# Attention scores from high and low parts in three single-pass matmuls, in a two-layer hybrid encoder

**Trace summary.** One profiled execution on the slowest core, in us unless ns is written; L12 is line 12 of the kernel. 1 busy time (PEld: TensorE's weight loads), 2 busy tenths in 40 slices (PEclk: granted clock), 3 DMA queues, 4 the chain that ended last, 5 costly groups with the idle time before them and its releaser, 6 DMA issues.

```text
span 1288.3 us, 16979 instructions
## 1 busy us (share of the span) xinstructions
PE 1275.7 (99%) x6944; PEld 1054.8 (82%) x6944; DVE 790.2 (61%) x1057; ACT 615.4 (48%) x929; POOL 135.7 (11%) x133
## 2 busy tenths in 40 slices
PE   9999999999999999999999999999999999999997
PEld 8877778888888888888898777778988888888886
DVE  7888898866444444342378988978654444443425
ACT  5787675445333333311276877644553333332112
POOL 2043610000000000000020553100100000000000
PEclk9999999999999999999999999999999999999999
DMA  5475666422333333433145757563233333333332
GB/s 198 155 176 123 135 136 169 146 90 91 95 97 96 98 98 98 131 98 99 53 132 160 169 105 160 123 192 111 66 115 98 98 99 98 98 97 128 91 96 111
DMA packets 44156, 152.34 MB, mean 118 GB/s; under 512 B 4944, under 2 KB 9456, under 8 KB 42928
## 3 DMA queue, kind: packets, MB, share of 16 engines
q1 hardware_dynamic: 38160, 130.01, 32.2%
q0 software_dynamic: 5920, 21.26, 10.0%
HBM read 142.86 MB, written 6.29 MB: 116 GB/s over the span
## 4 chain that ended last, share of the span: by engine, by line
PE 95%; DVE 3%; issue 1%; POOL 0%; DMA 0%; ACT 0%; DVEq 0%
PE ps L892 18%; PE ps L894 18%; PE ps L893 18%; PE ps L1050 10%; PE ps L1051 9%; PE ps L1052 9%; PE ps L939 5%; PE ps L1264 2%; PE ps L1277 1%; PE ps L918 1%; PE ps L1042 1%; PE ps L1248 1%; PE ps L1237 1%; DVE cv L1499 0%; PE ps L1211 0%
## 5 line engine op out<-in xcount | busy, mean ns | idle before, releaser
L892 PE MATMUL ps<-hhi,whi 128*128 128x512 f32 x1040 | 409.9, 394 | 0.0
L894 PE MATMUL ps<-hhi,wlo 128*128 128x512 f32 x1040 | 405.0, 389 | 0.0
L893 PE MATMUL ps<-hlo,whi 128*128 128x512 f32 x1040 | 405.0, 389 | 0.0
L637 ACT ACTIVATE whi<-raw 128x1024 fp32r<-128x1024 f32 x208 | 219.4, 1057 | 218.2 <-DMA raw<-in_units 218.2
L1335 DVE TENSOR_TENSOR wlo<-raw,whi 128x1024 fp32r<-128x1024 f32 x168 | 205.3, 1224 | 148.1 <-ACT whi L637 148.1
L892 PEld LDWEIGHTS ps<-hhi,whi 128*128 128x128 f32 x1040 | 195.2, 188 | 47.7 <-issue 8.4
L894 PEld LDWEIGHTS ps<-hhi,wlo 128*128 128x128 f32 x1040 | 195.2, 188 | 41.2
L893 PEld LDWEIGHTS ps<-hlo,whi 128*128 128x128 f32 x1040 | 195.3, 188 | 39.5
L1050 PE MATMUL ps<-whi,uhi 128*128 128x512 f32 x352 | 137.1, 390 | 0.0
L1052 PE MATMUL ps<-wlo,uhi 128*128 128x512 f32 x352 | 137.0, 389 | 0.0
L1051 PE MATMUL ps<-whi,ulo 128*128 128x512 f32 x352 | 136.9, 389 | 0.0
(11 more groups left out here) (185 smaller groups left out, 1543.6 us busy)
## 6 DMA issues: line engine op xcount, KB each, us to landing
raw<-in_units SPq DMA_DIRECT2D x208, 512.0 KB, 3.6
wlo<-in_units POOLq DMA_DIRECT2D x40, 512.0 KB, 5.7
gb<-in_gb SPq DMA_DIRECT2D x5, 1024.0 KB, 5.7
h_kept<-hb SPq DMA_DIRECT2D x2, 2048.0 KB, 8.8
ha<-h_kept SPq DMA_DIRECT2D x2, 2048.0 KB, 9.6
hb<-in_x SPq DMA_DIRECT2D x4, 512.0 KB, 5.9
v_rep<-v_tm SPq DMA_DIRECT2D x32, 64.0 KB, 3.0
out_y<-hb SPq DMA_DIRECT2D x8, 256.0 KB, 2.0
```

Source lines behind the costliest of these rows:

```text
L637: A(whi[:, m % RING, :], raw[:, m % RING, :], ACT.Copy).then_inc(unit_hi, 1)
L892: mm(out, whi[:, slot, cols], xhi, start=start, stop=False)
L893: mm(out, whi[:, slot, cols], xlo, start=False, stop=False)
L894: return mm(out, wlo[:, slot, cols], xhi, start=False, stop=stop)
```

**Old kernel.**

| what | value |
|---|---|
| median of 3 runs | 1290.99 us (1290.06 to 1291.03) |
| the profiled execution | 1290.05 us, span 1288.3 us |
| TensorE matmuls | 1275.7 us, 99% of the span |
| VectorE | 790.2 us, 61% |
| ScalarE | 615.4 us, 48% |
| GpSimd | 135.7 us, 11% |
| granted TensorE clock, mean | 0.998 |
| chain that ended last | TensorE 95%, VectorE 3%, issue 1% |
| the scores (L1277) | 128 instructions, 402 ns each, 18.1 us in all |

**Task.**

```python
def hybrid_layer(h, ...):
    proj = h @ w_in                                   # (512, 1024) @ (1024, 3360)
    q, k, v, z, xbc, dt_raw = jnp.split(proj, splits, axis=-1)
    q = rope(q.reshape(bsz, s, 8, 64))                # 8 query heads
    k = rope(k.reshape(bsz, s, 2, 64))                # 2 key heads
    attn_out = window_attention(q, k, v, attn_sink)   # |i-j| <= 128
    ...                                               # conv, SiLU, bidirectional SSD, gate, RMS norm -> ssd_out
    mix = jnp.concatenate([attn_out, ssd_out], axis=-1) @ w_out
    h = layer_norm(DEEPNORM_ALPHA * h + mix, ln1_g, ln1_b)
    ...                                               # gated MLP with a width-3 conv
    return layer_norm(DEEPNORM_ALPHA * h + ffn, ln2_g, ln2_b)

# inside window_attention, for one block of 128 queries
    sc = jnp.einsum("bqhgd,bkhd->bhgqk", q_blk, k_blk) * scale
    sc = jnp.where(mask, sc, MASK_VALUE)
    m = jnp.maximum(jnp.max(sc, axis=-1, keepdims=True), sink_b)
    p = jnp.exp(sc - m)
```

**Modification.** The scores are no longer made by one float32 matmul of query and key, but by three float32r matmuls: high by high, low by high, high by low. A new step "QS" makes the parts: after a query or key is turned, ScalarE copies it rounded to float32r (the high part) and VectorE subtracts that from the full value (the low part). The parts of the queries lie in the places of `ahi` and `alo` where the attended values are put later; those of the keys lie in `k_hi` and `k_lo`. Since the scores no longer read `qk`, the first two tables of the state-space mixer, which lie over the queries, wait only for the low parts, and they are made at step 7 instead of 15 and 16. The compiler makes two TensorE instructions of each float32 matmul (128 in the trace for 64 in the program) and one of each float32r matmul.

```diff
--- before.py
+++ after.py
@@ -133,8 +133,14 @@
         if 0 <= i < 8:
             steps += [("AX", i)]
         steps += [("SH" if n >= U_CONV else "S", n + AHEAD)]
-        if n in (16, 17):
-            steps += [("MV", 1 if n == 16 else 3)]
+        if n == 7:
+            steps += [("MV", 0), ("MV", 1)]
+        if n == 17:
+            steps += [("MV", 3)]
+        if n == 1:
+            steps += [("QS", 4)]
+        if U_Q <= n < U_Q + 4:
+            steps += [("QS", n - U_Q)]
         steps += [("F", n)]
         if n == 5:
             steps += [("AA", 0), ("AO", 0), ("SM", 0)]
@@ -148,8 +154,6 @@
             steps += [("PT", i - 1)]
         if 1 <= i < 8 and n - 1 - U_CONV not in SILU_POOL:
             steps += [("SIL2", n - 1 - U_CONV), ("XS", n - 1 - U_CONV)]
-        if n == 15:
-            steps += [("MV", 0)]
         if n == 18:
             steps += [("SE", 1), ("SF", 0)]
         if U_CONV <= n < U_Z:
@@ -266,6 +270,7 @@
         own_w = at("own_w", 8, [P, 2, NBLK, P], F32R)
         off_w = at("off_w", 16, [P, 2, NBLK, P], F32R)
         qk = at("qk", 20, [P, 5, TOK])
+        k_hi, k_lo = at("k_hi", 12, [P, TOK], F32R), at("k_lo", 14, [P, TOK], F32R)
         sqr = [at(f"sqr{n}", kb, [P, TOK]) for n, kb in enumerate((20, 22, 24, 26))]
         rms_sum = [at("rms_sum0", 28, [P, TOK]), at("rms_sum1", 30, [P, TOK])]
         rms_hi, rms_lo = at("rms_hi", 20, [P, TOK], F32R), at("rms_lo", 22, [P, TOK], F32R)
@@ -337,6 +342,7 @@
         conv_tanh, silu_done = sem("conv_tanh"), sem("silu_done")
         aux_full, t_evac, cb_done = sem("aux_full"), sem("t_evac"), sem("cb_done")
         proj_copied, rope_swapped, rope_done = sem("proj_copied"), sem("rope_swapped"), sem("rope_done")
+        qk_high, qk_low = sem("qk_high"), sem("qk_low")
         v_done, tanh_done, zs_done = sem("v_done"), sem("tanh_done"), sem("zs_done")
         v_spread, tanh_raw = sem("v_spread"), sem("tanh_raw")
         xd_done, seg_full = sem("xd_done"), sem("seg_full")
@@ -470,6 +476,10 @@
         def token_cols(s):
             return slice(s * SEQ, (s + 1) * SEQ)
 
+        def query_key(x, k, i):
+
+            return x[:, i, :] if i < QPK else k[:]
+
         def valued(n):
 
             return ps[:, 4 + n % 4, 0:2 * QPK * SQ].rearrange("p (j t q) -> p j t q", j=QPK, q=SQ)
@@ -609,7 +619,7 @@
 
                         if i == 0:
                             pool.wait_ge(cum_done, L + 1)
-                            pool.wait_ge(as_full, L * 8 + 8)
+                            pool.wait_ge(qk_low, L * 5 + 5)
                         elif i == 2:
                             pool.wait_ge(pt_done, L * 8 + 7)
                         elif i == 3:
@@ -753,6 +763,10 @@
                             wait_aux_full(act, L, ("DTT", 0))
                         dst = zt[:] if i == U_V else qk[:, 4 if i == U_K else i - U_Q, :]
                         A(dst, ps[:, unit_bank(i), :], ACT.Copy).then_inc(proj_copied, 1)
+                    elif what == "QS":
+
+                        act.wait_ge(rope_done, L * 5 + (i + 1) % 5 + 1)
+                        A(query_key(ahi, k_hi, i), qk[:, i, :], ACT.Copy).then_inc(qk_high, 1)
                     elif what == "E":
 
                         c = i - U_Z
@@ -1268,16 +1282,17 @@
                     elif what == "AS":
                         t, m = ATTN[i]
                         if i < 2:
-                            pe.wait_ge(rope_done, L * 5 + (5 if i else 3))
+                            pe.wait_ge(qk_low, L * 5 + (5 if i else 3))
                         if i:
                             pe.wait_ge(as_exp, L * 8 + i)
+                        keys = token_cols(t // 2)
                         for n in range(2):
-                            for g in range(2):
-                                rows = slice(g * HEAD, (g + 1) * HEAD)
-                                last = mm(ps[:, 2 + g, n * SEQ:(n + 1) * SEQ],
-                                          qk[rows, 2 * m + n, t * BLK:(t + 1) * BLK],
-                                          qk[rows, 4, (t // 2) * SEQ:(t // 2 + 1) * SEQ], start=True, stop=True,
-                                          skip_group_check=True)
+                            for q, k in ((ahi, k_hi), (alo, k_hi), (ahi, k_lo)):
+                                for g in range(2):
+                                    rows = slice(g * HEAD, (g + 1) * HEAD)
+                                    last = mm(ps[:, 2 + g, n * SEQ:(n + 1) * SEQ],
+                                              q[rows, 2 * m + n, t * BLK:(t + 1) * BLK], k[rows, keys],
+                                              start=q is ahi and k is k_hi, stop=k is k_lo, skip_group_check=True)
                         last.then_inc(as_full, 1)
                     elif what == "RS":
 
@@ -1594,6 +1609,10 @@
                         dve.wait_ge(proj_copied, L * 6 + (1 if i == 4 else 3 + i))
                         chain(V.tensor_tensor(x, x, cst("cos").unsqueeze(1).broadcast_to((P, NSEQ, SEQ)), ALU.mult))
                         V.tensor_tensor(qk[:, i, :], qk[:, i, :], ropet[n % 2][:], ALU.add).then_inc(rope_done, 1)
+                    elif what == "QS":
+                        dve.wait_ge(qk_high, L * 5 + (i + 1) % 5 + 1)
+                        V.tensor_tensor(query_key(alo, k_lo, i), qk[:, i, :], f(query_key(ahi, k_hi, i)),
+                                        ALU.subtract).then_inc(qk_low, 1)
                     elif what == "SC":
 
                         dve.wait_ge(own_full, L * 8 + i + 1)
```

**Predicted.** The prediction took TensorE to bound the kernel. A gain of 3.4 us from shorter score blocks, less 0.3 us allowed for a late moment, gave a forecast of 1287.9 us, in a range of 1285.9 to 1292.0 us.

**After the run.** Run time stayed within half a per cent, up by 0.19%.

The changed kernel takes 1292.90 us (median of 20 runs, 1291.45 to 1294.96), the kernel before in the same comparison 1290.07 us (20 runs, 1289.81 to 1291.82). The ratio is 1.0019, with a 95% interval of 1.0013 to 1.0025: slower by about 0.2%. The profiled execution took 1293.05 us, its span is 1291.3 us.

What follows compares the result with a forecast made beforehand.

Steps and rivals of the forecast that it cites:

- It fits: Ahead of each layer's first block: five copies of about 0.6 us and five subtractions of about 0.7 us find room.
- the only bound until the seventh block: Where the scores are made, nothing but TensorE stands on the chain until a layer's seventh block; afterwards VectorE leads.
- The size of the gain: Each block of scores on TensorE takes 0.89 us instead of 1.13, 0.24 less, if the two halves overlap.
- the seven blocks of a layer that were to count: 14 of 16 score blocks count, 3.4 us in all; a shorter eighth block only lengthens TensorE's wait for VectorE.
- The rival that was named: Score halves do not overlap: 1.68 us a block, 0.55 more, sixteen times, about 1299.8 us; chance of slower 0.16.
- a term of 0.3 us: Allowance of 0.3 us for a late moment from the copies and subtractions ahead of each layer's first block.
- The two tables end no wait: Moving the two tables earlier on GpSimd ends no wait that the prediction could see; no gain was counted.

**Why the prediction was wrong.**

The forecast was 1287.9 us, in a range of 1285.9 to 1292.0, with faster as the likeliest outcome; the kernel took 1292.90 us against 1290.07. The forecast also started from 1290.99 us, the median of three runs, 0.9 above the 1290.07 of twenty.

**The main cause** is where the parts of the queries stand in the order of ScalarE and VectorE. With the parts alone added to the kernel before, the scores still in float32, it took 1292.90 us against 1289.95: a loss of 2.95 us. That this is the very time of the changed kernel is chance: the three passes take 1.4 us of it back, and most runs of the changed kernel lose about as much in another way, told under what stays open. With the parts made one step later and the two tables at their old place, everything else of the change kept, it took 1289.14 us against 1290.06: no loss, and a gain. Either step alone was not enough: 1291.71 us with the parts later, 1293.03 with the tables back.

- **"It fits" was the step that failed.** The prediction compared busy time with the length of a stretch (VectorE 37.5 and ScalarE 35.9 of 46 us), found room for five copies and five subtractions a layer, and allowed 0.3 us. The room was there, as the kernel with the parts later and the tables back shows. But the copy of a high part stood in ScalarE's list ahead of the next unit's work and behind a rotation that VectorE had yet to do; ScalarE idled 2.57 us there, the convolution of unit 7 began at 64.17 instead of 61.90 us, and VectorE came to the first mask of the scores at 69.98 instead of 68.41 us. In place of the 0.3 us the new work cost 2.95, measured with the parts alone. A sum of busy time can't show that; the order of one engine's list against the other's can.
- **VectorE had nothing to spare.** The prediction took TensorE as the only bound until the seventh block, and the chain that ended last does show nothing else there. But in the kernel before, VectorE waited about 1 us for TensorE at each of the first two blocks and was then busy without a break up to 103 us: from the second mask on it took 6.87 us a block (75.14, 82.01, 88.87, 95.74), TensorE 6.73. In the changed kernel the 1.08 us of waiting at the second block made up for most of the lateness (75.54 against 75.14 us at the second mask). But then VectorE met a product of GpSimd: a step of 4 elements took 1.27 us instead of 0.16, and the third mask came at 83.37 instead of 82.01 us. From there the blocks followed at VectorE's pace, 6.86 us instead of 6.73 in the kernel with the parts alone, and TensorE waited for banks: 2.9 us in the changed kernel, none before. How much of the loss is the late start and how much the held step, no run separates. With the parts later and the tables early the first mask was on time (68.46 us), held steps alone brought the third to 83.43 us, and the first layer took 74.60 us as in the changed kernel; with the parts later and the tables back the step at the second block took 0.72 us.
- **The size of the gain was too large.** It was put at 0.24 us for each block, 0.89 us from first start to last end instead of 1.13, from pairs that overlap. They do overlap, every 0.12 us, but the first pair takes 0.22 us and the last one 0.28 until its end, so the block is 0.97 us (67.00 to 67.97 in the kernel with the parts later and the tables back). From its start to that of the next product it is 0.90 us instead of 1.06. By both counts the gain is 0.16 us, 1.1 and not 1.7 for the seven blocks of a layer that were to count. In that kernel the layers were 0.97 and 1.00 us shorter than before (74.17 to 73.20, 74.19 to 73.19); in the order of the change, where VectorE sets the pace, the three passes gain 0.69 us in the first layer (75.28 with the parts alone, 74.59 with the three passes besides).
- **The rival that was named did not happen.** Slower by halves that run one after the other would have been 1299.8 us; the slowdown came by another way, which the prediction had as a term of 0.3 us.
- **"The two tables end no wait"** was right, and with the order of the change they cost nothing (1293.03 us with them put back). But with the parts later and the tables early, the tables ran beside the first maximum, a step of 4 elements on VectorE took 1.74 us instead of 0.16 and ended with GpSimd's table, and the kernel stayed at 1291.71 us. The Trainium skill, page "SBUF — State Buffer", section "Who interferes with whom", says that a VectorE instruction with two inputs in SBUF contends with a GpSimd instruction that reads SBUF, and calls the pair of ports that they share an exclusive lock. This trace agrees: both inputs of that step are in SBUF, and the two end at 72.18 and 72.17 us.

**What stays open.** The fastest run of the changed kernel is 1.64 us above the fastest of the kernel before (1291.45 and 1289.81), and this is the lateness just told: with the two tables put back, which left the median as it was (1293.03 us), a profiled execution of 1291.70 us has layers of 74.59 and 75.27 us against 74.17 and 74.19, 1.50 us more in all. The rest of the 2.83 us between the medians is that 16 of 20 runs lie in a group over 0.9 us above the fastest, before 6 of 20. By the counts this group goes with the scores in passes more than with the parts or their order: 8 of 11 runs lie in it with the parts later and the tables back, 8 of 11 with two passes only, 2 of 7 with the parts alone.

Two profiled executions in such a group, of the changed kernel and of the same with two passes only, each show one stop of 0.9 us inside an attended-value product, and with the slow matmuls behind it that product holds TensorE 1.57 and 1.54 us longer, about as much as these executions lie above the fastest run of their kernel (1.60 and 1.58 us). The four profiled executions of kernels with three passes that lie in a lower group show no stop. In both executions with a stop, an instruction page was read only as a 512 KB transfer ended. That the late page makes the stop is what the two traces suggest, not what an experiment showed. The reading ended at least 0.5 us ahead of either stop. In the kernel before, too, a page was read within that product (745 to 746 us, as a transfer of a low part ended), and there was no stop. The changed kernel with its instruction stream moved by 128 places had a profiled execution as slow as the upper group (1293.16 us) and no stop in it. Moving the instruction stream by 32 places, or taking the additional matmuls away, left most runs in the upper group, and the kernel before with a shifted stream lost 0.96 us at the median with an interval that includes none. Why the stop comes so much more often with the change is not settled.

The Trainium skill, page "Runtime: NRT & Kernel Launch", section "Instruction fetch mechanics", has instructions refilled in blocks of 16 KiB at a cost that is mostly hidden. The instruction queue of the changed kernel moves 56 packets in 0.92 MB, which agrees in size; whether the stops are such a cost, no run here shows.

```profile
q8 instruction: 56, 0.92, 0.3%
```

**What to carry to other kernels.**

Where work is added to engines that look free, write down the order of each engine's list and ask, for each new instruction, what it waits for and what stands behind it; a copy that waits for another engine belongs one step later, where its input has long been there. Look for the engine behind the pacing one that has nothing to spare: here VectorE, with the parts alone, was 1.69 us late at the first mask (70.10 and 68.41 us), and the first layer became 1.11 us longer, whatever the busy shares said. Lateness also moves an engine against another: the step that met GpSimd's product cost 1.1 us more by that. And the ends of a short block count: here the first pair and the last took 0.22 and 0.21 us to what followed, those between 0.12, so 0.2 of the 0.90 us of a block lay at its ends.

**What the runs showed of the hardware.**

- A step of VectorE on 128 by 4 elements, 0.16 us otherwise, lasted until a GpSimd instruction beside it ended: 1.74 us under the tables; 1.27 us (77.73 to 79.00) under a product of GpSimd from 77.68 to 78.98 us in the changed kernel, and 1.30 us (77.80 to 79.10) under the same product from 77.79 to 79.08 us in the kernel with the parts alone.
- Three single-pass products with the rows halved take 0.90 us a block where the float32 product that they replace takes 1.06, counted to the start of the next product; six pairs at the 0.12 us of the inner ones would be 0.7 us.
- TensorE stopped for 0.9 us within a run of 128 matmuls that are 29 ns apart, waiting for nothing that the profile names, in two of the traces; the product behind started 1.57 and 1.54 us late.
